# A mixture-of-experts block: expert weights in ten chunks of SBUF instead of six, two experts a loop trip, TensorE's matmuls in another order

**Profiler page.** How to read it: one execution, slowest core, us unless ns; L and a number is a source line. 1 busy time by engine, 2 the same in 40 slices (tenths; PEclk the granted TensorE clock), 3 DMA queues, 4 the chain that set the end, 5 groups by cost and what they waited for, 6 DMA issues and landing times.

```text
span 1204.5 us, 14941 instructions
## 1 busy us (share of the span) xinstructions
PE 1130.1 (94%) x5904; PEld 510.0 (42%) x5904; DVE 320.7 (27%) x561; ACT 221.5 (18%) x296; POOL 30.6 (3%) x27
## 2 busy tenths in 40 slices
PE   8989999999999999999999999999999999999996
PEld 6878999653333333333333333333333333333332
DVE  4597756341111111111211111111111111111112
ACT  4335423021111111111111111111111111111111
POOL 1040001100000000000000000000000000000000
PEclk9999999999999999999999999999999999999999
DMA  7734356639999999999999999999999999999994
GB/s 256 222 134 157 120 165 260 272 150 374 423 430 429 428 428 429 429 429 428 428 429 429 428 428 430 428 429 428 428 429 429 428 428 430 428 429 428 428 429 192
DMA packets 47626, 443.40 MB, mean 368 GB/s; under 512 B 4440, under 2 KB 8056, under 8 KB 23032
## 3 DMA queue, kind: packets, MB, share of 16 engines
q1 hardware_dynamic: 46264, 439.78, 87.9%
q10 hardware_dynamic: 1344, 3.35, 0.9%
HBM read 441.68 MB, written 1.44 MB: 368 GB/s over the span
## 4 chain that ended last, share of the span: by engine, by line
PE 65%; DMA 22%; DVE 9%; ACT 2%; issue 2%; SPq 0%; POOL 0%; DVEq 0%; ACTq 0%; POOLq 0%
PE psum L742 29%; DMA ring<-in_w_gu 19%; PE psum L776 14%; PE psum L705 3%; PE psum L677 2%; DVE hg L1250 2%; PE psum L755 2%; PE psum L424 2%; PE psum L419 2%; PE psum L420 2%; DVE hg L1247 1%; DMA rel_rows<-hg 1%; DVE hg L1245 1%; PE psum L764 1%; ACT hg L931 1%
## 5 line engine op out<-in xcount | busy, mean ns | idle before, releaser
L742 PE MATMUL psum<-ring,hg 128*64 128x512 f32 x2048 | 459.4, 594 | 3.5 <-DMA ring<-in_w_gu 3.2
L742 PEld LDWEIGHTS psum<-ring,hg 128*64 128x64 f32 x2048 | 143.3, 137 | 306.4 <-issue 281.1
L776 PE MATMUL psum<-ring,hg 128*64 128x512 f32 x1024 | 233.8, 598 | 8.0 <-ACT hg L931 8.0
L776 PEld LDWEIGHTS psum<-ring,hg 128*64 128x64 f32 x1024 | 67.8, 136 | 130.7 <-issue 115.1
L929 ACT ACTIVATE hg<-hg 128x512 f32<-128x512 f32 x32 | 20.1, 629 | 500.5 <-DVE hg L1244 500.5
L1241 DVE COPY qk_region<-psum 128x512 f32<-128x512 f32 x32 | 22.1, 692 | 243.4 <-PE psum L705 243.4
L1235 DVE TENSOR_SCALAR idx_region<-cst,tiny 128x128 f32 x64 | 19.3, 344 | 250.2 <-PE psum L776 248.7
L1244 DVE TENSOR_SCALAR hg<-psum 128x512 f32<-128x512 f32 x32 | 22.1, 692 | 235.3 <-PE psum L742 235.3
L419 PE MATMUL psum<-hT_r,slot_r 128*128 128x256 f32 x288 | 73.9, 293 | 5.0 <-DVE qk_region L1031 5.0
L420 PE MATMUL psum<-x_r,slot_r 128*128 128x256 f32 x288 | 72.4, 288 | 0.0
L719 PE MATMUL psum<-hg 64*128 64x512 f32 x264 | 65.6, 615 | 0.3 <-ACT hg L937 0.3
(11 more groups left out here) (237 smaller groups left out, 785.6 us busy)
## 6 DMA issues: line engine op xcount, KB each, us to landing
ring<-in_w_gu SPq DMA_DIRECT2D x128, 2048.0 KB, 20.6
ring<-in_w_down SPq DMA_DIRECT2D x64, 2048.0 KB, 18.1
ring<-in_w_in SPq DMA_DIRECT2D x11, 2048.0 KB, 8.2
ring<-in_w_out SPq DMA_DIRECT2D x2, 2048.0 KB, 14.0
ring<-in_w_up_a SPq DMA_DIRECT2D x1, 2048.0 KB, 12.4
ring<-in_w_up_b SPq DMA_DIRECT2D x1, 2048.0 KB, 7.7
ring<-in_w_in SPq DMA_DIRECT2D x1, 1184.0 KB, 8.9
x_sb<-in_x SPq DMA_DIRECT2D x2, 512.0 KB, 5.3
```

The source lines that it names most:

```text
L742: last = mm(psum[half * 64:half * 64 + 64, b, :], xgT_sb[:, a:a + SLOTS], slot_gu(c, b, half)[:, jj], start=(j == 0), stop=(j == NJ - 1), ...
L776: last = mm(psum[half * 64:half * 64 + 64, 2, :], actT_sb[:, a:a + SLOTS], slot4(s)[:, k, half * 512:(half + 1) * 512], start=(m == 0), st ...
```

**Old kernel.**

| what | value |
|---|---|
| device time, median of 3 | 1206.82 us |
| profiled execution: time, span | 1206.7 us, 1204.5 us |
| TensorE (PE) matmuls busy | 1130.1 us (94%) |
| VectorE (DVE) busy | 320.7 us (27%) |
| ScalarE (ACT) busy | 221.5 us (18%) |
| chunks of w_gu, w_down loaded | 128, 64 |
| moved by DMA | 443.40 MB, 368 GB/s over the span |
| PE waits for VectorE ahead of the activation's transposes | 33.0 us in 26 items |
| mean granted TensorE clock | 0.994 |

**Computes.**

```python
x = x + merged @ w_out[l]
x = x + moe_ffn(rmsnorm(x, norm_ffn[l]), ...)
return rmsnorm(x, norm_final)

# moe_ffn: 256 tokens, top 4 of 32 experts
logits = xt @ w_router + b_router
top_val, top_idx = lax.top_k(logits, TOP_K)
gates = jax.nn.softmax(top_val, axis=-1)
# for each expert e, with its tokens xb:
gu = xb @ w_gu[e] + b_gu[e]                    # w_gu[e]: 1024 x 2048
gate, lin = gu[:, :D_FF], gu[:, D_FF:]
gate = jnp.minimum(gate, 7.0); lin = jnp.clip(lin, -7.0, 7.0)
act = (lin + 1.0) * gate * jax.nn.sigmoid(1.702 * gate)
y = act @ w_down[e] + b_down[e]                # w_down[e]: 1024 x 1024
# every token gets the sum of its four y, weighted by gates
```

**Modification.**

- SBUF is laid out anew: a seventh slot, and three regions of phase one (the sigmoids; q, k and the gate; the attention biases with v) that serve as chunks once phase one has done with them. That makes ten homes: w_gu of even items has four, w_gu of odd items four, w_down two that every item uses.
- The first ten chunks (all of item 0, w_gu of item 1) are issued in phase one, as their homes come free, the first of them ahead of w_out's second half; the expert biases are loaded later in phase one. The first 18 items' loads don't read the table.
- The loop takes two items a trip. If the number of items is odd, an empty one is added; here it is 32.
- In an item TensorE finishes the gate half of the last chunk first, so that VectorE starts on it; the gather of the next item is taken from behind the second chunk to either side of the activation's transposes, the transposes of the combine's one-hot from between the down chunks to ahead of them, and the transposes of the gathered tokens to between the down chunks.
- At the end the down biases are added ahead of the last combine; the gain is multiplied in ahead of the norm's root, and the last scaling and the store are shared by VectorE with SyncE and ScalarE.

```diff
+SLOTS_IN_RING = 7
...
-USED_BEFORE = [PRE_LOADS[s] if s < RAW else 0 for s in range(RING)]
-MOE_SLOT = [0, 3, 1, 4, 2, 5]
+GU_HOME = [[6, 9, 0, 8], [4, 7, 2, 5]]
+DOWN_HOME = [3, 1]
+AHEAD = 16
...
+        sig_ab = sb("sig_ab", CHUNK)
+        bias_vb = sb("bias_vb", CHUNK)
...
+        qk_region, silu_g = qk_silu[:, 0:3072], qk_silu[:, 3072:CHUNK]
+        sig_a, sig_b = sig_ab[:, 0:NJ * S], sig_ab[:, NJ * S:CHUNK]
+        bias_region, vb_region = bias_vb[:, 0:3072], bias_vb[:, 3072:CHUNK]
+        homes = [ring[:, n, :] for n in range(SLOTS_IN_RING)] + [sig_ab[:, :], qk_silu[:, :], bias_vb[:, :]]
+        wr_sb = lvl[:, 0:NJ * NE].bitcast(F32)
...
+                if n == N_PRE - 1:
+                    src = gu_v[0:1, :, 0:2, :].rearrange("e p j n -> (e p) j n")
+                    sp.dma_start(homes[GU_HOME[0][0]].rearrange("p (j n) -> p j n", j=2), src).then_inc(gu_loaded[0][0], 16)
...
+            def load_gu(e, p, c):
+                src = gu_v[bass.ds(e, 1), :, 2 * c:2 * c + 2, :].rearrange("e p j n -> (e p) j n")
+                sp.dma_start(homes[GU_HOME[p][c]].rearrange("p (j n) -> p j n", j=2), src).then_inc(gu_loaded[p][c], 16)
+
+            def load_down(e, c):
+                src = down_v[bass.ds(e, 1), :, 4 * c:4 * c + 4, :].rearrange("e p m n -> (e p) m n")
+                sp.dma_start(slot4(DOWN_HOME[c]), src).then_inc(down_loaded[c], 16)
+
+            sp.wait_ge(o_mm, 1)
+            load_gu(0, 0, 1)
+            sp.wait_ge(w_used[slot_of(len(ORDER))], PRE_LOADS[slot_of(len(ORDER))])
+            load_gu(0, 0, 2)
+            load_gu(0, 0, 3)
+            load_down(0, 0)
+            sp.wait_ge(w_used[slot_of(len(ORDER) + 1)], PRE_LOADS[slot_of(len(ORDER) + 1)])
+            load_down(0, 1)
+            load_gu(1, 1, 0)
+            sp.wait_ge(merge_ready, NJ)
+            load_gu(1, 1, 1)
+            sp.wait_ge(out_mm, 2 * NT)
+            load_gu(1, 1, 2)
+            load_gu(1, 1, 3)
+
+            def reload_gu(e, p, used):
+
+                for c in range(4):
+                    sp.wait_ge(gu_used[p][c], used)
+                    load_gu(e, p, c)
+
+            def reload_down(e, item):
+
+                sp.wait_ge(down_used, item)
+                load_down(e, 0)
+                sp.wait_ge(y_mm, item + 1)
+                load_down(e, 1)
+
+            with sp.Fori(0, AHEAD // 2) as t:
+                reload_gu(t * 2 + 2, 0, t + 1)
+                reload_down(t * 2 + 1, t * 2 + 1)
+                reload_gu(t * 2 + 3, 1, t + 1)
+                reload_down(t * 2 + 2, t * 2 + 2)
+            reload_down(AHEAD + 1, AHEAD + 1)
...
+            with sp.Fori(AHEAD // 2 + 1, n_trips) as t:
+                for p in range(2):
+                    e = sp.value_load(table[0:1, bass.ds(t * 2 + p, 1)], min_val=0, max_val=NE - 1)
+                    reload_gu(e, p, t)
+                    reload_down(e, t * 2 + p)
+            for r in range(NT):
+                sp.wait_ge(out_ready, r + 1)
+                sp.dma_start(out[0, r * P:(r + 1) * P, 0:512], out_sb[:, r, 0:512]).then_inc(out_stored, 16)
...
-                    s = MOE_SLOT[c]
-                    pe.wait_ge(w_loaded[s], (i + PRE_LOADS[s] + 1) * 16)
-                    for jj in range(2):
-                        j = 2 * c + jj
-                        a = ((j % 4) * 2 + j // 4) * SLOTS
-                        for b in range(2):
+                    pe.wait_ge(gu_loaded[p][c], t * 16 + 16)
+                    for b in range(2):
+                        for jj in range(2):
+                            j = 2 * c + jj
+                            a = ((j % 4) * 2 + j // 4) * SLOTS
                             for half in range(2):
                                 last = mm(psum[half * 64:half * 64 + 64, b, :], xgT_sb[:, a:a + SLOTS],
-                                          slot_gu(c, b, half)[:, jj], start=(j == 0), stop=(j == NJ - 1),
+                                          slot_gu(p, c, b, half)[:, jj], start=(j == 0), stop=(j == NJ - 1),
                                           skip_group_check=True)
-                    last.then_inc(w_used[s], 1)
-                    if c == 1:
-                        pe.wait_ge(combT_ready, i + 1)
-                        pe.wait_ge(pick_ready, i + 2)
-                        gather()
...
                 pe.wait_ge(y_ready, i + 1)
                 for r, half in halves:
                     combine(r, half)
+                pe.wait_ge(pick_ready, i + 2)
+                gather(0)
                 pe.wait_ge(act_ready, i + 1)
                 for c in range(4):
                     last = nc.tensor.transpose(psum[:, 2, c * P:(c + 1) * P], act_sb[:, c * P:(c + 1) * P], ident)
                 last.then_inc(actT_mm, 1)
-                pe.wait_ge(xg_rows_ready, i + 2)
-                gather_T()
+                gather(1)
+                for r in range(NT):
+                    tr = nc.tensor.transpose(psum[:, 0, r * P:(r + 1) * P], comb[:, r, :], ident)
+                tr.then_inc(combT_mm, 1)
                 pe.wait_ge(actT_ready, i + 1)
-                for c in range(4, RING):
-                    s = MOE_SLOT[c]
-                    pe.wait_ge(w_loaded[s], (i + PRE_LOADS[s] + 1) * 16)
+                for c in range(2):
+                    pe.wait_ge(down_loaded[c], i * 16 + 16)
                     for k in range(4):
...
-                    if c == 4:
-                        last.then_inc(w_used[s], 1)
-                        pe.wait_ge(xg_ready, i + 2)
-                        for r in range(NT):
-                            tr = nc.tensor.transpose(psum[:, 3, r * P:(r + 1) * P], comb[:, r, :], ident)
-                        tr.then_inc(combT_mm, 1)
+                    if c == 0:
+                        last.then_inc(down_used, 1)
+                        pe.wait_ge(xg_rows_ready, i + 2)
+                        gather_T()
                 last.then_inc(y_mm, 1)
-            pe.wait_ge(combT_ready, n_items + 1)
+
+            with pe.Fori(0, n_trips) as t:
+                item(t, 0)
+                item(t, 1)
+            pe.wait_ge(xg_ready, n_trips * 2 + 1)
             pe.wait_ge(gates_ready, 1)
             for r in range(NT):
                 last = nc.tensor.transpose(psum[:, 3, r * P:(r + 1) * P], gates4[:, r].rearrange("p g e -> p (g e)"),
                                            ident)
             last.then_inc(gatesT_mm, 1)
-            pe.wait_ge(y_ready, n_items + 1)
-            for r, half in halves:
-                combine(r, half)
             pe.wait_ge(gatesT_ready, 1)
             for r, half in halves:
                 rows = slice((2 * r + half) * NE, (2 * r + half + 1) * NE)
                 mm(psum[:, 4 + 2 * r + half, :], gatesT_sb[rows, r * P:(r + 1) * P], bias_dn[rows, :],
-                   start=False, stop=True, skip_group_check=True).then_inc(all_mm, 1)
+                   start=False, stop=True, skip_group_check=True)
+            pe.wait_ge(y_ready, n_trips * 2 + 1)
+            for r, half in halves:
+                combine(r, half).then_inc(all_mm, 1)
...
+            act.wait_ge(y_mm, 1)
...
                 act.wait_ge(gate_ready, i + 1)
                 f(sig_sb, gate_sb, ACT.Sigmoid, scale=ALPHA).then_inc(sigm_ready, 1)
                 act.wait_ge(actT_mm, i + 1)
                 f(actT_sb, psum[:, 2, :], ACT.Copy).then_inc(actT_ready, 1)
+                act.wait_ge(combT_mm, i + 1)
+                f(combT_sb, psum[:, 0, 0:NT * P], ACT.Copy).then_inc(combT_ready, 1)
                 act.wait_ge(gather_mm, i + 2)
                 f(xgT_sb, psum[:, 3, :], ACT.Copy).then_inc(xg_ready, 1)
-                act.wait_ge(combT_mm, i + 1)
-                f(combT_sb, psum[:, 3, 0:NT * P], ACT.Copy).then_inc(combT_ready, 1)
                 act.wait_ge(y_mm, i + 2)
                 f(y_sb, psum[:, 2, :], ACT.Copy).then_inc(y_ready, 1)
+
+            with act.Fori(0, n_trips) as t:
+                item(t * 2)
+                item(t * 2 + 1)
             for n in range(2 * NT):
                 act.wait_ge(all_mm, n + 1)
-                f(sig_a[:, n * 512:(n + 1) * 512], psum[:, 4 + n, :], ACT.Square, scale=D ** -0.5,
+                f(hg[:, n * 512:(n + 1) * 512], psum[:, 4 + n, :], ACT.Square, scale=D ** -0.5,
                   accum_out=ms[:, n:n + 1]).then_inc(final_ss, 1)
+            for r in range(NT):
+                act.wait_ge(gained, 2 * (r + 1))
+                act.wait_ge(final_rs, r + 1)
+                f(out_sb[:, r, 512:D], out_sb[:, r, 512:D], ACT.Copy, scale=rs[:, r:r + 1]).then_inc(out_ready_act, 1)
+                act.wait_ge(out_ready_act, r + 1)
+                act.dma_start(out[0, r * P:(r + 1) * P, 512:D], out_sb[:, r, 512:D]).then_inc(out_stored, 16)
...
-                dve.wait_ge(xg_mm, i + 2)
-                v.tensor_copy(xg_sb, psum[:, 3, :]).then_inc(xg_rows_ready, 1)
-
-                dve.wait_ge(w_used[MOE_SLOT[3]], i + (USED_BEFORE[MOE_SLOT[3]] + 1))
```

(131 more changed lines are left out.)

61 lines of the change are left out of this document (23 added, 38 removed).

**Effect.** Run time went down by 1.4%.

The changed kernel takes 1191.82 us (median of 4 runs, 1188.42 to 1193.09) against 1207.76 us for the kernel before on the same chip (1206.48 to 1211.89). The ratio is 0.9858, 95% interval 0.9841 to 0.9875: 1.4% faster, where 1181 us was forecast with 1174 to 1190 as its range. The profiled execution took 1188.4 us (span 1186.6), the fastest of the four; the other three have spans of 1189.5 to 1191.3.

A forecast was written before the change was run, and what follows sets the result against it. DMA's chunk stream was taken to bound the expert loop, TensorE nearly level: DMA end 1164.5 + 0.5 + 3.6 matmuls + 9.3 rest = span 1178, plus 2.3 us gives 1180 to 1181. Forecast 1181 us, range 1174 to 1190.

The forecast's parts named there:

- The stream's new end: Expert loop's chunk loads: 182 chunks at 4.89 us plus start loss, so DMA ends near 1164.5, 21 us sooner.
- its term for losses: Start of the chunk stream, where slots free slowly: 3 to 4 us added to the 890 us of loads.
- The queue of the kernel before stood waiting for the routing table up to 270.96: Before the loop: six chunks are in, DMA stands at 2 GB/s from 264 to 271, second item issued at 270.96.
- The down reload waits for the item before, so DMA might idle 1 us an item: Loop's in-order load queue: 1 us idle an item would cancel the gain, giving 1212 us; held unlikely, slower given 0.04.
- The tail: Kernel's end: after the last chunk TensorE needs 3.6 us for its matmuls, with 0.5 us also added to the span.
- The rest behind the last down matmul: Kernel's end: 11.45 us falls to 9.3 as bias matmuls (1.11) leave it and halved last multiplies save about 1 us.
- A shorter item is worth nothing beyond staying under the 29.3 us that DMA takes: Expert loop: TensorE's item falls from 28.75 to about 27.3 us; its shorter waits gain nothing by themselves.
- From span to time: Whole kernel: 2.3 us, by which the time exceeds the span, takes 1178 to 1180 to 1181 us.

**Why the prediction was right in direction and wrong in size.**

The forecast was 1181 us (1174 to 1190); the measured time is 1191.82, out of the range. The measured gain has two causes that work only together. The first is the one forecast: ten chunks instead of six are in SBUF when the first home comes free at 271 us, so DMA, which then streams at 429 GB/s, ends 17.6 us sooner (1167.8 against 1185.4). With the four early chunks of item 1 put off until the routing table was ready, and everything else kept, the kernel took 1207.3 us and nearly the whole gain was gone. The second is TensorE's shorter item (27.54 us instead of 28.75), which the prediction held to be worth nothing by itself: with the order inside an item put back, and the ten chunks kept, the kernel took 1206.3 us and nearly the whole gain was gone as well.

An item is one expert with its tokens; its weights are six chunks of 2 MB, four of gate and up (gu) and two of down. A home is the place in SBUF that a chunk is loaded into, and it comes free when the matmuls of its last user are done.

By steps:

- *The stream's new end, forecast 1164.5, measured 1167.8.* The step is right and its term for losses was too small: 3 to 4 us were added for the start alone. The 182 chunks at 4.89 us from 271.4 on would be in by 1161.4. The trace has 2.7 us lost at the start, 2.4 us in a pause at 740 to 750 us, where the order of the loads changes from "gu of item i+2, then down of item i+1" to "gu, then down of the same item", and the rest, 1.3 us, in small dips. The pause was not in the sum, though the two loops in the diff show the change of order; with the first order kept to the end it was gone (428 GB/s from 700 to 800 us instead of 417).
- *The queue of the kernel before stood waiting for the routing table up to 270.96.* Only in part: its wait for the table ended at 267.2 us, and the next chunk went out when the first matmuls of item 0 had freed its home. By these times loading without the table would have moved nothing by itself; the four more homes did.
- *The down reload waits for the item before, so DMA might idle 1 us an item (the stated way to a slower kernel): did not come.* From 301 to 700 us DMA moved 429 GB/s. The gu chunks in flight cover the wait, except at the one item where the order changes.
- *The tail, forecast as 0.5 + 3.6 us of matmuls behind the last chunk.* This step failed, and with 3.9 us it is the largest term of the miss. DMA's end at 1167.8 and the last down matmul's end at 1175.8 are 8.0 us apart, not 4.1; in the trace before, the same two points (1185.4 and 1193.05) had been 7.7 us apart. TensorE waited last for the fourth gu chunk of the last item (landed 1159.46), and then had 16.3 us of work in a row: that chunk's matmuls, combine, gathers, transposes and both halves of down. The down chunks landed during that work and were waited for by nobody. The run with the first load order kept to the end tells the two readings apart: its stream ended at nearly the same time (1169.0), but a whole item of work came behind its last wait, and it took 1203.7 us.
- *The rest behind the last down matmul, forecast 9.3 us.* It took 10.8: only 0.65 us of the 11.45 was saved. The shared last multiplies and the store gave what was forecast (about 1 us): from the end of the squares to the end it took 5.25 us instead of 6.43. The 1.1 us of the bias matmuls were not saved. They stand ahead of the combine now, but still on the chain, with the transposes of the gates and their copy (0.38, 0.44 and 1.14 us), and the squares of the norm follow the combine in a row (2.41 us); from the last down matmul to the end of the squares it took 5.55 us instead of 5.02.
- *A shorter item is worth nothing beyond staying under the 29.3 us that DMA takes.* This step failed too, although the sum didn't suffer from it. With the order of the matmuls inside the item put back and all else kept, an item took 28.83 us, under 29.3, and the kernel took 1206.3 us: TensorE never waited for a chunk, and its own pace set the end. The limit is less than 29.3, because the chunks loaded ahead need no time in the loop. TensorE has to do 32 items from 267.6 to the 1175.8 that DMA allows, so the pace to be under was (1175.8 - 267.6)/32 = 28.4 us. Before the change it was (1193.05 - 267.1)/32 = 28.9 us; the four chunks more, 19.6 us less the pause and the other losses, took about 0.5 us an item off it. 28.75 was just under the old limit and is above the new one, 27.54 is below both. (The item had been forecast at about 27.3 with nothing added; the gather of the next item, now split in two, takes 2.02 us instead of 1.72.)
- *One part works only with the other.* The new order alone in the six-chunk kernel gave a ratio of 0.9993 (the 1.2 us waits for the activation came back as waits for chunks, 35.0 us in all), ring and new end with the old order gave 0.9979, both together 0.9858. Before the change the two resources were level, and taking one of them away showed the other.
- *From span to time.* For the profiled execution the misses are 3.3 + 3.9 + 1.5 = 8.7 us, which make 1178 into 1186.6. That execution was the fastest of the four. The three other executions have spans 2.9 to 4.7 us above that, with a mean clock of 0.990 to 0.991 instead of 0.992. So 3.4 us between its time and the median (1188.42 and 1191.82) lie in no term of the sum. These executions have no trace. What such a difference can be is seen in the traces of two experiments. Between the last matmul of the output projection and item 0 lie 15.9 us in the changed kernel (clock 1.00), but 19.3 us in the run with the order put back, with the clock at 0.50 from 260 to 264; likewise 15.1 us before and 18.5 us with the new order alone. That is 3.4 us, on the path in each case. That it also explains these three executions is likely, not shown.

The Trainium skill states in "DMA: Bandwidth & Descriptors", section "Where 436 GB/s comes from", a ceiling of 435.2 GB/s for the 16 ports into SBUF. The trace agrees: 429 GB/s from 301 to 700 us and from 800 to 1100 us, within 2% of it. The same section says that for loads from HBM a limit of about 358 GB/s binds. Here, with one core running, it did not: 429 GB/s, and the measurement decides.

**What to carry to other kernels.**

In this kernel DMA and TensorE were nearly level, and what follows is worked out from its numbers. There, a head start of the loads and a shorter loop body are one change, not two: a lead of L us over n items lowers the pace that TensorE needs by L/n (here by about 0.5 us), and an item just under DMA's time for it can then be what sets the end. Compute both ends and take the later: n items at TensorE's pace from the start of the loop, and the bytes at the full rate from the moment the queue is refilled. For the tail, ask which chunk TensorE will wait for last and add all the serial work behind it; the last byte may be another one. And where loads of one queue change their order, look for a load whose slot is released only by the item just before: here no transfer was in flight to cover that wait, and 2.4 us were lost.

**What the runs showed that was not expected.**

The stretch between the output projection and the loop, about 15 us of short matmuls between waits, ran at the full clock of 2.4 GHz in some traces and partly at 1.2 GHz in others, with the same instructions in it. Stretches of the kernel after, then of the run with the new order alone:

```profile
252.00:256.00 4.00, 2.84 (x24) 2.41 (x24) 2.18 (x2) 0.36 (x2) 0.87 (x2) 1.00 0.95 406
256.00:260.00 4.00, 3.79 (x35) 3.63 (x33) 2.85 (x14) 1.88 (x2) 0.00 (x0) 1.00 1.05 446
```

```profile
252.00:256.00 4.00, 3.08 (x25) 2.62 (x23) 2.00 (x2) 0.69 (x2) 0.86 (x2) 0.97 0.95 406
256.00:260.00 4.00, 3.76 (x19) 3.76 (x19) 2.32 (x10) 1.88 (x2) 0.00 (x0) 0.50 1.05 451
```

TensorE was busy for 2.84 us of the four before it kept its clock, and for 3.08 us before it lost it. Why it fell in one and not in the other is not shown, and each kernel has only one trace. Over the eight runs with the order put back the time roughly follows the mean clock: 1206.7 to 1208.3 us at 0.987, 1205.2 to 1205.5 at 0.993. The Trainium skill's "TensorE: Matmul & The Clock Gate", section "Part 1: The HAM clock gate (the 'warmup' mystery)", gives a table of two states, half rate at 1.2 GHz and full rate at 2.4 GHz; the 0.50 of the one 4 us stretch and the 1.00 of the other agree with that.
